# A hybrid attention and pooling step: the front of the kernel reordered around one tile of rows

### Which function is being tuned?

```python
def _front(x, c, pos, w_ada, b_ada, w_in):
    mod = jax.nn.silu(c) @ w_ada + b_ada
    shift, scale, gate = jnp.split(mod, 3, axis=-1)
    h = (_layer_norm(x) * (1.0 + scale[:, None, :].astype(jnp.float32))
         + shift[:, None, :].astype(jnp.float32)).astype(x.dtype)
    proj = h @ w_in
    cuts = np.cumsum([D_ATTN, D_KV, D_KV, D_ATTN, D_POOL])
    q, k, v, g_attn, u, g_pool = jnp.split(proj, cuts, axis=-1)
...
def _back(x, o_attn, g_attn, o_pool, g_pool, gate, w_out, ln_g, ln_b):
    mixed = jnp.concatenate([o_attn * jax.nn.silu(g_attn), o_pool * jax.nn.silu(g_pool)], axis=-1)
    y = mixed @ w_out
    r = DN_ALPHA * x + gate[:, None, :] * y
    return (_layer_norm(r) * ln_g.astype(jnp.float32) + ln_b.astype(jnp.float32)).astype(x.dtype)
```

### What does the change do?

The sixth tile of rows (index 5) is loaded behind the first modulation part and the first weight block, and its statistics and normalisation move back in program order. The fourth modulation part is loaded ahead of the ninth tile. Slices 0 and 1 of chunk 0 are copied from PSUM to a new SBUF tile `xT0` by VectorE (`first_copy`), and `first_high` and `h_full(0, 1)` read that copy. On TensorE one `keep_busy` goes and the bridge grows from 4 to 5; both high products of chunk 0 (and unit 0's low-weight product) come ahead of the transposes and products of chunk 1. Later in the front, VectorE writes all four kept slices ahead of `h_full(12)`, and its `samples_low` follow all of `h_full`. The fourth weight block `load_w(3)` waits for two early counts.

```diff
--- before.py
+++ after.py
@@ -169,7 +169,7 @@
 EARLY = [("p", 0, k) for k in range(2, KT)]
 KEPT = [("p", c, k) for a in range(1, 4) for c in range(2) for k in (2 * a, 2 * a + 1)]
 DVE_COPIES = (4, 5)
-DVE_ORDER = [2, 3, 0, 1, *DVE_COPIES] + list(range(10, len(LATER)))
+DVE_ORDER = [0, 1, 2, 3, *DVE_COPIES] + list(range(10, len(LATER)))
 
 
 def full_count(m):
@@ -301,6 +301,7 @@
     w_raw = place("w_raw", [P, RAW, KT, P])
     r_raw = top[0] - RAW * D * 4
     wo_raw = place("wo_raw", [P, RAW, D], at=r_raw)
+    xT0 = place("xT0", [P, 2, CW], at=r_raw + (RAW - 1) * D * 4)
 
     wo_rest = place("wo_rest", [P, KT - RAW, D], at=r_q)
     assert (KT - RAW) * D <= NQ * 4 * QB
@@ -389,7 +390,7 @@
     dve_step = sem("dve_step"); c_done = sem("c_done"); stats_done = sem("stats_done"); mod_done = sem("mod_done")
     hx_done = sem("hx_done"); hlo_v = sem("hlo_v"); dve_free = sem("dve_free"); rope_done = sem("rope_done")
     d_done = sem("d_done"); max_done = sem("max_done"); p_done = sem("p_done"); pt2_done = sem("pt2_done"); mix_done = sem("mix_done")
-    vte_done = sem("vte_done"); mlo_v = sem("mlo_v"); mlo_p = sem("mlo_p"); r_done = sem("r_done"); g_done = sem("g_done"); wlo_v = sem("wlo_v"); wlo_e = sem("wlo_e"); consts_v = sem("consts_v")
+    vte_done = sem("vte_done"); mlo_v = sem("mlo_v"); mlo_p = sem("mlo_p"); r_done = sem("r_done"); g_done = sem("g_done"); wlo_v = sem("wlo_v"); wlo_e = sem("wlo_e"); xc0_v = sem("xc0_v"); consts_v = sem("consts_v")
     wph_done = sem("wph_done"); wpl_done = sem("wpl_done"); dhi_done = sem("dhi_done"); dlo_done = sem("dlo_done")
 
     pool_step = sem("pool_step"); rstd_done = sem("rstd_done"); wlo_done = sem("wlo_done"); hlo_p = sem("hlo_p"); sum_done = sem("sum_done")
@@ -495,19 +496,21 @@
             sp.dma_start(consts[:], consts_d).then_inc(ld_c, 16)
             load_x(3)
             load_x(4)
-            load_x(5)
             load_ada(0)
             load_w(0)
+            load_x(5)
             load_w(1)
             load_ada(1)
             load_ada(2)
             load_x(6)
             load_x(7)
+            load_ada(3)
             load_x(8)
-            load_ada(3)
             load_w(2)
             sp.dma_start(cosT[:], cos_d).then_inc(ld_cs, 16)
             sp.dma_start(sinT[:], sin_d).then_inc(ld_cs, 16)
+            sp.wait_ge(hhi_done, hi_count(("p", 0, 1)))
+            sp.wait_ge(hx_done, full_count(1))
             load_w(3)
             sp.dma_start(wp[:], w_pool).then_inc(ld_small, 16)
             sp.wait_ge(ada_done, 4)
@@ -639,7 +642,7 @@
                     if m == 0:
                         pe.wait_ge(ld_c, 16)
                     if 4 <= m < 6:
-                        pe.wait_ge(hx_done, full_count(m - 4))
+                        pe.wait_ge(xc0_v, m - 3)
                     elif m >= 6 and m - 2 in DVE_COPIES or m >= 12:
                         pe.wait_ge(hx_done, full_count(m - 2))
                     elif m >= 8:
@@ -912,23 +915,22 @@
             keep_busy(9)
             x_transpose(0, 1)
             early_transpose(0, 1)
-            keep_busy(1)
             ada(0, range(0, 4))
             early_transpose(2, 3)
             ada(0, range(4, KT))
+            early_transpose(4, 5)
+            select(0)
+            bridge(5)
+            first_products(0, w_hi)
+            first_products(1, w_hi)
+            first_products(0, w_lo)
+            ada(1, range(0, 4))
             x_transpose(2, 3)
-            select(0)
-            early_transpose(4, 5)
-            bridge(4)
-            first_products(0, w_hi)
+            x_transpose(4, 5)
             first_products(2, w_hi)
-            x_transpose(4, 5)
-            ada(1, range(0, 4))
-            first_products(0, w_lo)
+            ada(1, range(4, KT))
+            first_products(3, w_hi)
             first_products(2, w_lo)
-            ada(1, range(4, KT))
-            first_products(1, w_hi)
-            first_products(3, w_hi)
             select(1)
             x_transpose(6, 7)
             first_products(1, w_lo)
@@ -952,11 +954,10 @@
             low_pair(1, 2)
             high_pair(0, 3)
             high_pair(1, 3)
-            x_transpose(14)
             low_pair(0, 3)
-            x_transpose(15, 16)
+            x_transpose(14, 15)
             low_pair(1, 3)
-            high_products(4, range(KT), range(17, len(LATER)))
+            high_products(4, range(KT), range(16, len(LATER)))
             low_products(4, range(KT))
             high_products(5, range(KT))
             low_products(5, range(KT))
@@ -1022,8 +1023,8 @@
                 for m in ms:
                     _, c, k = LATER[m]
                     act.wait_ge(mod_done, 1)
-                    act.wait_ge(xt_done, m + 1)
-                    act.activation(h_hi[:, c, k, :], transposed_bank(m)[:, 0:CW], ACT.Identity, bias=shT[:, k, 0:1],
+                    act.wait_ge(xc0_v, m + 1)
+                    act.activation(h_hi[:, c, k, :], xT0[:, m, :], ACT.Identity, bias=shT[:, k, 0:1],
                                    scale=s1T[:, k, 0:1]).then_inc(hhi_done, 1)
 
             def early_copy(e):
@@ -1133,14 +1134,14 @@
             normalise(3)
             early_copy(0)
             normalise(4)
-            normalise(5)
             early_copy(2)
             evac_ada(0)
             w_high(0)
             early_copy(4)
             first_high(0, 1)
+            w_high(1)
+            normalise(5)
             h_high(("p", 1, 0), ("p", 1, 1))
-            w_high(1)
             evac_ada(1)
             kept_high(0, 2, 3)
             kept_high(1, 2, 3)
@@ -1156,8 +1157,9 @@
             h_high(("p", 2, 0), ("p", 2, 1))
             kept_high(0, 6, 7)
             kept_high(1, 6, 7)
-            h_high(("s", 2, 0), ("p", 2, 2), ("p", 2, 3))
+            h_high(("s", 2, 0))
             evac_unit(1)
+            h_high(("p", 2, 2), ("p", 2, 3))
             h_high(("s", 2, 1))
             evac_unit(3)
             h_high(*[("p", 2, k) for k in range(4, KT)])
@@ -1247,8 +1249,11 @@
 
                 for m in ms:
                     kind, c, k = LATER[m]
-                    b = transposed_bank(m)
-                    dve.wait_ge(xt_done, m + 1)
+                    b = xT0[:, m, :] if m < 2 else transposed_bank(m)
+                    if m < 2:
+                        dve.wait_ge(xc0_v, m + 1)
+                    else:
+                        dve.wait_ge(xt_done, m + 1)
                     if kind == "s":
                         ks = slice(4 * k, 4 * k + 4)
                         dve.wait_ge(mod_done, 2 * k + 2)
@@ -1266,8 +1271,6 @@
                     if i >= HX:
                         dve.wait_ge(hlo_p, i - HX + 1)
                     dve.wait_ge(mod_done, k // 2 + 1)
-                    if m < 2:
-                        dve.wait_ge(hhi_done, hi_count(LATER[m]))
                     dve.tensor_scalar(hx[:, i % HX, 0:pw], b[:, 0:pw], s1T[:, k, 0:1], shT[:, k, 0:1], ALU.mult, ALU.add).then_inc(hx_done, 1)
 
             def kept_full(*xs_):
@@ -1282,6 +1285,11 @@
                         copied_second(dve, k)
                     src = (xT, xT1)[c][:, k - 2, :]
                     dve.tensor_scalar(hx[:, i % HX, :], src, s1T[:, k, 0:1], shT[:, k, 0:1], ALU.mult, ALU.add).then_inc(hxe_v, 1)
+
+            def first_copy(*ms):
+                for m in ms:
+                    dve.wait_ge(xt_done, m + 1)
+                    dve.tensor_copy(xT0[:, m, :], transposed_bank(m)[:, 0:CW]).then_inc(xc0_v, 1)
 
             def early_copy(*es):
                 for e in es:
@@ -1460,14 +1468,17 @@
             dve.wait_ge(thc_done, 1)
             dve.scalar_tensor_tensor(cpad[:, :, 0:9], thc[:], 1.0, cT[:], ALU.add, ALU.mult).then_inc(c_done, 1)
             x_stats(4)
-            x_stats(5)
-            early_copy(1, 3)
+            early_copy(1)
+            first_copy(0, 1)
+            early_copy(3)
             for m in range(HIST):
                 last = dve.memset(invc[:, m:m + 1], 1.0 / (m + 1))
             link(last)
+            early_copy(5)
             modulation(0)
-            h_full(2, 3, 0, 1)
-            early_copy(5)
+            x_stats(5)
+            h_full(0, 1)
+            h_full(2, 3)
             h_full(*DVE_COPIES)
             w_low(1)
             modulation(1)
@@ -1479,14 +1490,10 @@
             x_stats(8)
             h_full(10, 11)
             modulation(3)
-            kept_full(*KEPT[8:10])
-            h_full(12)
-            kept_full(*KEPT[10:12])
-            h_full(13, 14)
+            kept_full(*KEPT[8:12])
+            h_full(*range(12, len(LATER)))
             samples_low(0)
-            h_full(15, 16, 17)
             samples_low(1)
-            h_full(18, 19)
             evac_unit(0)
             evac_unit(2)
             w_low(2)
@@ -1624,9 +1631,10 @@
                 pool.tensor_tensor(gq[:, 0, :], gq[:, 0, :], gq[:, 4, :], ALU.add).then_inc(gate_sum, 1)
 
             pool.wait_ge(consts_v, 1)
-            for t in range(6):
```

(2 more changed lines are left out.)

### What did one profiled run look like?

How to read it: one execution, slowest core, us unless ns; L and a number is a source line. 1 busy time by engine, 2 the same in 40 slices (tenths; PEclk the granted TensorE clock), 3 DMA queues, 4 the chain that set the end, 5 groups by cost and what they waited for, 6 DMA issues and landing times.

```text
span 425.8 us, 6742 instructions
## 1 busy us (share of the span) xinstructions
PE 415.2 (98%) x2599; PEld 367.5 (86%) x2599; DVE 274.3 (64%) x548; ACT 132.4 (31%) x317; POOL 130.1 (31%) x103
## 2 busy tenths in 40 slices
PE   8999999999999999999999999999999999999993
PEld 3566898989999999889999999999998888888883
DVE  7679882111147676727756556674697988888875
ACT  3856631122110004424435354362581000000000
POOL 2377841221123221192243222421002333333300
PEclk9999999999999999999999999999999999999997
DMA  8999601526513301202100210101556232222231
GB/s 311 424 414 412 266 2 26 222 45 215 182 52 110 92 8 43 55 8 52 41 16 8 55 51 7 51 8 51 117 167 218 90 107 92 68 89 81 76 141 49
DMA packets 24071, 48.14 MB, mean 113 GB/s; under 512 B 11364, under 2 KB 14884, under 8 KB 22728
## 3 DMA queue, kind: packets, MB, share of 16 engines
q1 hardware_dynamic: 24040, 47.71, 32.9%
HBM read 41.71 MB, written 6.36 MB: 113 GB/s over the span
## 4 chain that ended last, share of the span: by engine, by line
PE 84%; DVE 2%; ACT 1%; POOL 1%; issue 0%; DVEq 0%; POOLq 0%; ACTq 0%
PE proj_ps L769 15%; PE proj_ps L771 15%; PE proj_ps L770 15%; PE proj_ps L899 8%; PE proj_ps L901 8%; PE proj_ps L900 8%; PE s_ps L805 3%; PE s_ps L828 2%; POOL h_lo L1593 1%; PE o_ps L852 1%; PE s_ps L623 1%; PE proj_ps L720 1%; PE proj_ps L707 1%; ACT Pb L1113 1%; PE o_ps L856 1%; PE o_ps L854 1%
## 5 line engine op out<-in xcount | busy, mean ns | idle before, releaser
L769 PE MATMUL proj_ps<-h_hi,w_hi 128*128 128x384 f32 x384 | 131.6, 343 | 0.0
L771 PE MATMUL proj_ps<-h_hi,w_lo 128*128 128x384 f32 x384 | 129.1, 336 | 0.0
L770 PE MATMUL proj_ps<-h_lo,w_hi 128*128 128x384 f32 x384 | 129.0, 336 | 0.0
L1581 POOL TENSOR_TENSOR w_lo<-w_raw,w_hi 128x1024 fp32r<-128x1024 f32 x16 | 40.9, 2559 | 144.7 <-ACT w_hi L1052 144.6
L769 PEld LDWEIGHTS proj_ps<-h_hi,w_hi 128*128 128x128 f32 x384 | 72.3, 188 | 2.1 <-issue 1.1
L770 PEld LDWEIGHTS proj_ps<-h_lo,w_hi 128*128 128x128 f32 x384 | 72.3, 188 | 0.0
L771 PEld LDWEIGHTS proj_ps<-h_hi,w_lo 128*128 128x128 f32 x384 | 72.2, 188 | 0.0
L899 PE MATMUL proj_ps<-wo_hi,m_hi 128*128 128x512 f32 (+1 forms) x152 | 58.7, 386 | 0.0
L900 PE MATMUL proj_ps<-wo_lo,m_hi 128*128 128x512 f32 (+1 forms) x152 | 58.4, 384 | 0.0
L901 PE MATMUL proj_ps<-wo_hi,m_lo 128*128 128x512 f32 (+1 forms) x152 | 58.4, 384 | 0.0
L1331 DVE SCALAR_TENSOR_TENSOR mixed<-th,proj_ps 128x384 f32<-128x384 f32 x24 | 13.3, 553 | 55.2 <-ACT th L1066 55.2
(11 more groups left out here) (201 smaller groups left out, 613.9 us busy)
## 6 DMA issues: line engine op xcount, KB each, us to landing
w_raw<-w_in SPq DMA_DIRECT2D x18, 512.0 KB, 5.4
wada<-w_ada SPq DMA_DIRECT2D x8, 1024.0 KB, 18.6
xs<-x_all SPq DMA_DIRECT2D x9, 512.0 KB, 7.6
xf<-x_all SPq DMA_DIRECT2D x9, 512.0 KB, 4.1
wada_late<-w_ada SPq DMA_DIRECT2D x2, 2048.0 KB, 8.6
y_out<-yr SPq DMA_DIRECT2D x8, 512.0 KB, 2.9
wo_raw<-w_out SPq DMA_DIRECT2D x4, 512.0 KB, 3.4
wo_rest<-w_out SPq DMA_DIRECT2D x4, 512.0 KB, 9.5
```

Of the source, the lines that this page charges most:

```text
L769: pe.matmul(bank[:, 0:CW], w_hi[:, w, k, :], hi, start=(k == 0), stop=False)
L770: pe.matmul(bank[:, 0:CW], w_hi[:, w, k, :], lo, start=False, stop=False)
L771: mm = pe.matmul(bank[:, 0:CW], w_lo[:, w, k, :], hi, start=False, stop=(k == KT - 1))
L1581: pool.tensor_tensor(w_lo[:, b % 2], w_raw[:, b % RAW], w_hi[:, b % 2].bitcast(F32), ALU.subtract).then_inc(wlo_done, 1)
```

### What were the times without the change?

| what | value |
|---|---|
| time, median of 3 | 427.64 us (427.6 to 427.82) |
| profiled execution | 427.56 us, span 425.8 us, mean granted clock 0.995 |
| PE busy | 415.2 us (98% of the span) |
| DVE busy | 274.3 us (64%) |
| ACT busy | 132.4 us (31%) |
| POOL busy | 130.1 us (31%) |
| chain that ended last | PE 84% of the span |

### Faster or slower?

The kernel needs nearly the same time, 0.27% more.

The changed kernel took 428.87 us (median of 9 runs, 428.34 to 429.23) against 427.65 us for the kernel before on the same chip (9 runs, 427.6 to 427.82): a ratio of 1.0027, with a 95% interval of 1.0018 to 1.0036. It is slower by 1.2 us. The profiled execution took 428.65 us with a span of 426.9 us, 1.1 us more than before.

What follows compares the result with a forecast made beforehand. The prediction took TensorE's own order to bound the front. It summed -0.7 (work), +0.8 and +0.4 (new waits), -0.3 (GpSimd's wait), -0.4 (absorbed delay) to about -0.2 us: 427.4 us, range 426.5 to 428.5 us.

Steps and rivals of the forecast that it cites:

- TensorE's own order bounds the front: Front: TensorE is busy nearly without a gap, so the end moves by what its stream loses and by waits.
- the 0.7 us of the sum: Front, TensorE: one idle pair removed, 0.95 us, a fifth bridge product added, 0.27 us; net 0.7 us less work.
- The first modulation part starts about 0.7 us sooner: Front: with the sixth tile no longer ahead, it and the chain behind start sooner by about the net work removed, 0.7 us.
- New waits of 0.8 and 0.4 us in the front: Front: unit 1 waits 0.8 us for the second weight block's high part; chunk 1 comes 0.4 us later through the sixth tile's scale.
- the forecast had the second modulation part 0 to 0.5 us later: End of the second modulation part: 0 to 0.5 us later than before, not earlier.
- The late part gives 0.3 us (GpSimd's wait) and the old wait takes up 0.4 us: Near 50 us: earlier kept slices remove GpSimd's 0.29 us wait; TensorE's 0.8 us wait absorbs 0.4 us of delay.
- the old wait of 0.8 us: Near 50 us: TensorE's wait for GpSimd's low parts, said to absorb a small delay, 0.4 us in the sum.
- The slower side by a lower clock: Near 20 us: TensorE, idle up to 1 us, loses its granted clock for a few microseconds, about 429.5 us; slower overall 0.15.

### Why was the prediction right or wrong?

The forecast was no measurable change, 427.4 us; measured was 428.87 against 427.65 us, slower by 0.27% (0.18 to 0.36%). It failed because it booked the late part of the change as a gain, and that part is a cost. The late part is what the change does between 44 and 58 us: VectorE scales all kept slices first and makes the sample rows' low parts last, TensorE puts transposes 14 and 15 together, and ScalarE copies unit 1 out ahead of two slices. The rest of the change is the front, up to 28 us.

**The main cause.** Two independent costs of like size. The late part alone, put on the kernel before, made it slower by 0.16% (0.07 to 0.24%), 0.67 us longer from `select(3)` (the transposes that deliver the last modulation part) to the first regular unit. In it GpSimd's last four low parts end 0.66 us later, counted from `select(3)`, and TensorE's products wait for them. The changed kernel with the late part taken out, so with the new front alone, was slower by 0.16% (0.08 to 0.25%). In the profiles of the kernels before and after, the front's delay is 0.43 us at `select(1)`, the second modulation part (0.58 us on the average over seven profiles). 0.43 and 0.67 us are the 1.10 us by which the span grew. Behind the first regular unit all eight kernels that were profiled take 364.6 to 364.7 us.

**Where the change acts.** Right up to about 44 us. It was said that TensorE's own order bounds the front and that the end moves by its work and its waits. The removed idle product is worth 0.85 us (from the first transposes to the first modulation product 1.41 instead of 2.26 us) and the longer bridge costs 0.22 us (1.28 instead of 1.06), so 0.63 us of work went, close to the 0.7 us of the sum. The waits decided the rest. Behind 44 us it is GpSimd's chain and not TensorE's order that sets the time.

**The first modulation part starts about 0.7 us sooner.** Right in direction, too small. Its transposes, `select(0)`, came 1.52 us sooner (17.38 against 18.90 us), and the means of the four profiles with the new front and the four with the old one, 17.36 and 18.85 us, say the same. The sum counted the removed product. What it left out is the load of the sixth tile, which no longer stands ahead of the modulation weights: the second half of the first modulation product began at 16.72 to 17.27 us in the four profiles with the old front, three of them with a wait of 0.26 to 0.62 us for these weights, and at 15.17 to 16.04 us with the new one.

**New waits of 0.8 and 0.4 us in the front.** Right in kind, too small in size. Unit 1's products did wait for the second weight block's high part (0.50 us where 0.8 was forecast), the second chunk's for the sixth tile (0.43 us where 0.4 was), and unit 0's for the high slices (0.42 us), which the sum had at nothing. Transposes 2 and 3 also moved to behind `select(0)`. All in all the way from `select(0)` to `select(1)` grew from 8.22 to 10.17 us, by 1.95 us. The two errors of size cancel by luck: the forecast had the second modulation part 0 to 0.5 us later, and it came 0.43 us later. With the late part put back and the second half of the second modulation product moved ahead of the products that wait for the sixth tile, this way took 9.52 us instead of 10.16, 0.64 us less, and the kernel 427.49 us instead of 427.99. So that wait stood on the path.

**The late part gives 0.3 us (GpSimd's wait) and the old wait takes up 0.4 us.** This is the step that failed, 0.7 us in the sum. GpSimd's wait of 0.29 us for a kept slice (a slice copied to SBUF early and scaled late) did go, as forecast. But two others came behind it, 0.63 and 0.90 us, for ScalarE's rounded slices. What TensorE needs last here is the low parts of the last four slices, and GpSimd gets to them only when VectorE has scaled the second half of the sample rows and ScalarE has rounded them and the slices behind. With the kept slices ahead of everything, VectorE comes 0.69 us later to the scaled slice that frees the PSUM bank of transpose 15. TensorE waited 0.62 us there, VectorE then 0.30 us for that transpose, and GpSimd's last group ended 14.43 instead of 13.76 us behind `select(3)`: 0.67 us lost where 0.3 was to be won. Nor did the old wait of 0.8 us take up the front's delay: with the new front and the old late orders it was there again at 0.84 us, shifted along with the front, since GpSimd starts from the same modulation part. A wait can take up a delay only if what it waits for is not delayed by the same thing.

**The slower side by a lower clock.** Near 20 us TensorE was to lose its granted clock. It did not happen. The granted clock reads 1.00 from 13 to 28 us, and a wait of 0.50 us is the longest there.

**What stays open.** The three late orders don't add. On the kernel before, VectorE's order alone cost 0.22% (0.13 to 0.31%) and the other two alone 0.21% (0.12 to 0.30%), the three together 0.16% (0.07 to 0.24%); in the profiles it is 0.98, 0.85 and 0.67 us. The end of GpSimd's last group gives each of these figures to 0.01 us. With TensorE's and ScalarE's orders alone most of the delay sits in two instructions of VectorE that take longer beside GpSimd, below; no run separated that from the order itself. The change also lets the load of the fourth weight block wait for two early counts, which no run tested alone; TensorE has no named wait for that load.

### What carries over to other kernels?

When several engines hand slices round in a ring of few buffers, an order that serves the one wait which the profile names has to be followed through to the next consumer on every engine: here GpSimd's named wait of 0.29 us was removed, and TensorE's of 0.62 us and GpSimd's of 0.90 us came up behind it. Count a wait as slack only after asking whether its releaser hangs on the same event as the delay. Loading something later is a trade: what moved ahead gained 1.5 us, and what moved behind has to be kept out of the in-order stream of the busiest engine until it is there.

### What did the runs show of the hardware?

**A VectorE instruction takes nearly twice as long when GpSimd begins first.** VectorE's subtraction for the sample rows' low parts has both inputs in SBUF. In the kernel before it began at 49.47 us and took 0.68 us. In the kernel before with TensorE's and ScalarE's late orders alone it began at 49.80 us, 0.24 us behind a subtraction of GpSimd, and took 1.30 us. GpSimd's side shows the reverse. The timeline of GpSimd, first of the changed kernel with the late part put back, 50.4 to 50.5 us (VectorE's subtraction began at 50.34 us there and took 0.67 us), then of the kernel before with TensorE's and ScalarE's late orders alone, 49.6 to 49.7 us:

```profile
50.35 1.52 POOL L1604 TENSOR_TENSOR h_lo<-hx,h_hi 128x384 fp32r<-128x384 f32 x1
...
49.56 1.00 POOL L1593 TENSOR_TENSOR h_lo<-hx,h_hi 128x384 fp32r<-128x384 f32 x1
```

Whichever began second took 0.5 to 0.6 us longer than the same instruction did when it began first, and 0.01 us between the starts was enough. VectorE's addition of the shift to `hs` was longer too, 1.21 instead of 0.77 us. The Trainium skill, page "SBUF — State Buffer", section "Who interferes with whom", says that a VectorE instruction with two SBUF inputs contends with a GpSimd instruction that reads SBUF, and that the order of issue decides which of the two is held back. The trace agrees, with 0.68 and 1.30 us on VectorE and 1.52 and 1.00 us on GpSimd; no run took GpSimd's work away to prove it.

**The first idle products change pace at a moment that differs from profile to profile.** The nine `keep_busy` products make two passes each. The passes load their weights in 0.34 us and follow one another every 0.85 us at first, then in 0.19 us and every 0.43 us, as at the lower and the higher of the clock's two levels (1.2 and 2.4 GHz), with TensorE busy without a break from 2.02 us on. The quick pace begins at 8.15 us in the profile of the kernel before, at 6.45 us in that of the kernel after, and between 5.47 and 8.12 us in the six others; in the kernels before and after the granted clock reads 1.00 all through these stretches, so that column doesn't show it. This is why their busy time was 11.02 us in the one and 10.19 us in the other. The timeline of TensorE's weight loads, of the kernel after:

```profile
5.59 0.34 PEld L739 LDWEIGHTS proj_ps<-vnew 128*128 128x128 f32 x1 [0.52 <-issue]
6.45 0.21 PEld L739 LDWEIGHTS proj_ps<-vnew 128*128 128x128 f32 x1 [0.52 <-issue]
6.89 0.19 PEld L739 LDWEIGHTS proj_ps<-vnew 128*128 128x128 f32 x1 [0.24 <-issue]
```

The Trainium skill, page "TensorE: Matmul & The Clock Gate", section "What's actually happening", says that the array runs at half its clock until it has been busy for a while, and that how many products run so differs between runs of one kernel. The traces agree on the two paces, with 0.85 and 0.43 us per pass; each kernel here has one profile, so the spread is between kernels whose first 12 us are nearly the same program. It matters little with the old front: the quick pace began at 8.15, 7.18, 6.28 and 5.47 us, and the first modulation part's transposes, `select(0)`, stood at 18.90, 18.49, 19.04 and 18.95 us, with 1.2 us of waits for the modulation weights in the last two. With the new front, where the pace rose latest (8.12 us) `select(0)` was latest too (17.83 against 16.95 to 17.38 us).
